# Chunk-attention QKV projections moved into the forgetting-attention loop, one matmul group after every second item

## The chip, the cores and the metric

The kernel runs on the 8 cores of one Trainium2 chip. Each core computes one of the 8 batch elements on its own, with the same program and the same weights; no core talks to another. The time is the device time in microseconds (us) of the slowest core. A core has a matmul engine (TensorE, "PE" in the profile), a vector engine (VectorE, "DVE"), a scalar engine (ScalarE, "ACT"), GpSimd ("POOL", which here only issues the weight loads) and SyncE ("SP", which issues the other transfers). Each engine works through its own list of instructions in order, and waits on semaphores for the others.

## The reference

One layer of a streaming encoder, per batch element 2048 tokens of 1024 channels, in float32:

```python
h = rmsnorm(x, g_mix_pre)
proj = h @ w_in          # fq, fk, fv (8 heads of 64 each), 8 forget-gate logits, cq, ck, cv (8 heads of 64)
y_fox = forgetting_attention(fq, fk, fv, f_logit)      # causal softmax, bias = cumulated log forget gates
y_chk = chunked_relpos_attention(cq, ck, cv, rel_bias) # own chunk of 64 and 8 chunks before, relative bias
y = concat(rmsnorm(y_fox), rmsnorm(y_chk))
x = x + rmsnorm(y @ w_out)
x = x + rmsnorm(memory_cross_attention(rmsnorm(x), mem, ...))   # 4 heads, 256 memory tokens
x = x + rmsnorm(square(relu(rmsnorm(x) @ w_ff1)) @ w_ff2)       # hidden size 4096
```

What matters here: forgetting attention ("FoX") needs fq, fk, fv and the gates; chunk attention needs cq, ck, cv; neither needs the other's.

## The kernel before

The tokens are done in four superblocks of 512 (`I` = 0 to 3, `NSB`). In each, the stages follow one another: the gates and six projections with 1 MB weight slabs (`fq, fk, fv, cq, ck, cv`), at I = 0 also the keys and values of the memory tokens (`mem_kv_prep`), then `attn_group("fox")`, `attn_group("chk")`, output projection, memory attention, and the feed-forward part. Nothing is scheduled by a planner: the order in which the Python code calls `S.add` is the order of the instructions on every engine, and `Sched` adds a semaphore wait wherever a buffer was last written or read by another engine.

**Projections.** A projection is four matmul groups of 8 matmuls, 512 columns each, into one PSUM bank. The banks come in turn from `rotAll` (six banks, 0 to 5). An eviction (`evac`, `evac_q`) copies the bank to SBUF, on ACT and DVE in turn. `evac_q`, for fq and cq, does two halves of 64 partitions with a scale, and after each a DVE `memset` of the 64 opposite partitions.

**FoX attention.** Four head pairs `m`. For each, the items are (key block j, head e), `nj` = 4I+4 key blocks times 2 heads: 8, 16, 24 and 32 items per pair at I = 0, 1, 2, 3. `stage_a` of an item is the QK matmul into a bank of `Spool`, the exponential on ACT (L655) into one of four `pt` tiles, and for the blocks on the diagonal a DVE mask (L659). `stage_b`, three items later (`LOOK = 3`), is the PV matmul into a bank of `Opool`. So PE's order is QK(i), PV(i-3), QK(i+1), PV(i-2) and so on. After item 8 of a pair (7 at I = 0) the normalisation of the pair before it is issued (`norm_pair`, `sq_pair`: four or five ACT instructions, L723, L725, L732, and two on DVE, L727). Chunk attention has the same form, with 16 items per pair (8 at I = 0).

**PSUM.** Eight banks: before, `Spool` has four (0, 1, 2, 7) and `Opool` four (3, 4, 5, 6).

**Weights.** `load_w` issues a DMA on the POOL queue into one of three slabs `wsl` (`NW = 3`); the load waits until PE has done the last matmul that used that slab. At I = 0 the loads come in this order: fq, fk, fv, cq, ck, cv, two of `w_mk`, two of `w_mv`, two of `w_out`.

Of the kernel before, what the change touches and what calls it, by code (L numbers as in the profile page):

```python
# [167 lines left out]
def build(stage=99):  # L168
# [66 lines left out]
    fkT = sb("fkT", [128, 4, S_TOK], BF16)  # L235
    B_fkT = [Buf(f"fkT{t}") for t in range(16)]
    fv = sb("fv", [128, 16, 4, 3, 64], BF16)
    B_fv = [Buf(f"fv{t}") for t in range(16)]
    ckT = sb("ckT", [128, 4, 1024], BF16)
    B_ckT = [Buf(f"ckT{t}") for t in range(8)]  # L240
    cv = sb("cv", [128, 8, 4, 3, 64], BF16)
    B_cv = [Buf(f"cv{t}") for t in range(8)]
# [33 lines left out]
    bank = [(pb[i], B_pb[i]) for i in range(6)] + [(pm, B_pm), (tpf, B_tp)]  # L276
# [71 lines left out]
    def load_w(src_ap):  # L348
        t, b = wsl.next()
        S.add("pool", (lambda e, t=t, src_ap=src_ap: e.dma_start(out=t[:], in_=src_ap)), writes=[b], dma=True)  # L350
        return t, b
# [53 lines left out]
    def mm_group(out_ap, pairs, reads, writes, first=True, last=True):  # L405
        def f(e):
            inst = None
            n = len(pairs)
            for i, (l, r) in enumerate(pairs):
                inst = e.matmul(out_ap, lhsT=l, rhs=r, start=(first and i == 0), stop=(last and i == n - 1))  # L410
            return inst
        S.add("pe", f, reads=reads, writes=writes)

    evac_tog = [0]

    def evac(out_ap, in_ap, reads, writes, scale=None):
        evac_tog[0] ^= 1
        if evac_tog[0]:
            if scale is None:
                S.add("act", (lambda e: e.copy(out=out_ap, in_=in_ap)), reads=reads, writes=writes)  # L420
            else:
                S.add("act", (lambda e: e.mul(out=out_ap, in_=in_ap, mul=scale)), reads=reads, writes=writes)
        else:
            if scale is None:
                S.add("dve", (lambda e: e.tensor_copy(out=out_ap, in_=in_ap)), reads=reads, writes=writes)
            else:
                S.add("dve", (lambda e: e.tensor_scalar(out=out_ap, in0=in_ap, scalar1=scale, scalar2=None, op0=ALU.mult)),
                      reads=reads, writes=writes)
# [94 lines left out]
    B_fq = B_ar[0:8]  # L523
    B_cq = B_ar[8:16]
    B_sq = B_ar[16:20]

    def evac_q(dst, B_dst, cc, bk, bb):
        evac_tog[0] ^= 1
        eng = "act" if evac_tog[0] else "dve"
        for e_ in range(2):  # L530
            h = 2 * cc + e_
            rows = slice(64 * e_, 64 * e_ + 64)
            zrows = slice(64 * (1 - e_), 64 * (1 - e_) + 64)
            if eng == "act":
                S.add("act", (lambda e, h=h, rows=rows: e.mul(out=dst[rows, h, :], in_=bk[rows, :], mul=0.125)),
                      reads=[bb], writes=[B_dst[h]])
            else:
                S.add("dve", (lambda e, h=h, rows=rows: e.tensor_scalar(out=dst[rows, h, :], in0=bk[rows, :], scalar1=0.125,
                                                                         scalar2=None, op0=ALU.mult)),
                      reads=[bb], writes=[B_dst[h]])  # L540
            S.add("dve", (lambda e, h=h, zrows=zrows: e.memset(dst[zrows, h, :], 0.0)), writes=[B_dst[h]])
    Spool = Rot([bank[0], bank[1], bank[2], bank[7]])
    Opool = Rot([bank[3], bank[4], bank[5], bank[6]])

    for I in range(NSB):
# [14 lines left out]
        def cumsum_block():  # L560
            for t in range(4):
                T = 4 * I + t
                fl, flb = fl_tiles[t]
                o0 = 32 + 16 * t
                S.add("pe", (lambda e, fl=fl, o0=o0: (e.matmul(pm[:, o0:o0 + 8], lhsT=tri_f, rhs=fl[:], start=True, stop=True),
                                                        e.matmul(pm[:, o0 + 8:o0 + 16], lhsT=ones_f, rhs=fl[:], start=True, stop=True))[1]),
                      reads=[flb, B_cf32], writes=[B_pm])
                S.add("dve", (lambda e, T=T, o0=o0: e.tensor_tensor(out=c_all[:, T, :], in0=pm[:, o0:o0 + 8], in1=carry[:, T, :], op=ALU.add)),
                      reads=[B_pm, B_carry[T]], writes=[B_c[T]])
                S.add("dve", (lambda e, T=T, o0=o0: e.tensor_tensor(out=carry[:, T + 1, :], in0=pm[:, o0 + 8:o0 + 16], in1=carry[:, T, :], op=ALU.add)),  # L570
                      reads=[B_pm, B_carry[T]], writes=[B_carry[T + 1]])
        groups = [("fq", 0), ("fk", 512), ("fv", 1024), ("cq", 1544), ("ck", 2056), ("cv", 2568)]
        ring0 = (I % 2) * 512
        for name, c0 in groups:
            wt, wb = load_w(w_in_v[:, :, c0:c0 + 512])
            if name in ("fq", "fk", "cq", "ck"):
                for cc in range(4):
                    bk, bb = rotAll.next()
                    mm_group(bk[:, :], [(wt[:, k, cc * 128:(cc + 1) * 128], hT[:, k, :]) for k in range(8)],
                             reads=[wb] + B_hT, writes=[bb])  # L580
                    if name == "fq":
                        evac_q(fq_sb, B_fq, cc, bk, bb)
                    elif name == "cq":
                        evac_q(cq_sb, B_cq, cc, bk, bb)
                    elif name == "fk":
                        evac(fkT[:, cc, tok0:tok0 + 512], bk[:, :], [bb], B_fkT[4 * I:4 * I + 4])
                    else:
                        evac(ckT[:, cc, ring0:ring0 + 512], bk[:, :], [bb], [B_ckT[(4 * I + t) % 8] for t in range(4)])
            else:
                for t in range(4):  # L590
                    T = 4 * I + t
                    bk, bb = rotAll.next()
                    mm_group(bk[:, :], [(hT[:, k, t * 128:(t + 1) * 128], wt[:, k, :]) for k in range(8)],
                             reads=[wb, B_hT[t]], writes=[bb])
                    src = bk[:, :].rearrange("p (m e d) -> p m e d", m=4, e=2, d=64)
                    if name == "fv":
                        evac(fv[:, T, :, 0:3:2, :], src, [bb], [B_fv[T]])
                    else:
                        evac(cv[:, T % 8, :, 0:3:2, :], src, [bb], [B_cv[T % 8]])
            if name == "fq":  # L600
                cumsum_block()
        nj = 4 * I + 4
        bI, bIb = biasI[I % 2], B_biasI[I % 2]
        S.add("dve", (lambda e, bI=bI, nj=nj: e.tensor_tensor(
# [4 lines left out]
        if I == 0:  # L609
            mem_kv_prep()  # L610
        if stage == 2:
            for cc in range(4):
                dump(fq_sb[:, 2 * cc, :], [B_fq[2 * cc]], cc * 128, 512)
                dump(fkT[:, cc, 0:512], B_fkT[0:4], 512 + cc * 128, 512)
            dump(fv[:, 0].rearrange("p a b c -> p (a b c)"), [B_fv[0]], 1024, 768)
            dump(c_all[:].rearrange("p a b -> p (a b)"), B_c[0:4], 1152, 128)
            dump(bI[:].rearrange("p a b -> p (a b)"), [bIb], 1280, 128)
            dump(cv[:, 1].rearrange("p a b c -> p (a b c)"), [B_cv[1]], 1408, 768)
            for cc in range(4):
                dump(cq_sb[:, 2 * cc, :], [B_cq[2 * cc]], 1536 + cc * 64, 512)  # L620
            return finish()
        yT, B_yT = actT.next()

        def attn_group(kind):
            for m in range(4):
# [69 lines left out]
                def stage_b():  # L695
                    idx, e_, Pt, Ptb, n0, n1, vap, vbuf = pend.pop(0)
                    Ot, Otb = Ob[e_]
                    fst = first_seen[e_]
                    first_seen[e_] = False
                    mm_group(Ot[:, n0:n1], [(vap, Pt[:, n0:n1])], reads=[Ptb, vbuf], writes=[Otb],  # L700
                             first=fst, last=(idx == last_idx[e_]))
# [5 lines left out]
                for idx in range(nitems):  # L707
                    stage_a(idx)
                    if idx >= LOOK:
                        stage_b()  # L710
                    if idx == min(DEFER, nitems - 1):
                        while deferred and deferred[0][0] <= G:
                            deferred.pop(0)[1]()
# [39 lines left out]
        deferred = []  # L753
        gcount = [0]
        attn_group("fox")
        if stage == 3:
            while deferred:
                deferred.pop(0)[1]()
            for cc in range(4):
                dump(yT[:, cc, :], B_yT, cc * 128, 512)  # L760
            return finish()
# [137 lines left out]
```

How the kernel before makes its waits and increments, by code:

```python
            def run(e, h):  # L109
                for op in self.ops[e]:
                    for k, v in op.waits:
                        h.wait_ge(sems[k], v)
                    inst = op.fn(h)
                    k, v = op.tok
                    inst.then_inc(sems[k], 16 if op.dma else 1)
                if e == final_wait_eng:
                    for k, v in finals:
                        h.wait_ge(sems[k], v)
```

## Time and profile before

| | |
|---|---|
| median of the runs shown | 1725.14 us (2 runs, 1721.1 to 1729.17) |
| the profiled execution's own time | 1725.65 us |
| its span on the slowest core (core 4) | 1724.0 us; the others 1705.5 to 1722.8 us |
| projections cq, ck, cv (I = 1, 2, 3) | 20.72 us each |
| FoX attention, I = 0, 1, 2, 3 | 22.97, 49.41, 67.14, 86.21 us |
| FoX items, I = 0, 1, 2, 3 | 32, 64, 96, 128 |

All times in the rows are microseconds from the start of the span, on core 4. In a timeline row the first number is the start, the second the time from there to the end of the last instruction of the row, "x" the number of instructions merged, and the bracket the idle time of the engine before it with what ended it. The end of a matmul in such a row includes its way through the array: matmuls of 512 columns start every 0.216 us at full clock while one is shown as 0.38 us long. PEclk is the granted clock of TensorE, 1.00 for 2.4 GHz and 0.50 for 1.2 GHz.

### The profile page before, as it was taken

What the parts mean: (1) busy time and instruction counts of PE and PEld (TensorE: products, weight loads), DVE (VectorE), ACT (ScalarE), POOL (GpSimd) and SP (SyncE); (2) the same over time, 40 slices, a digit from 0 to 9 for tenths busy, and PEclk for the clock granted to TensorE, in tenths of its full rate; (3) what the DMA queues carried; (4) which work ended last, traced back from release to release, by engine and by line L of the source; (5) the groups of instructions that cost most, each with busy time, mean ns of one, the idle gap of its engine ahead of it and who ended that gap; (6) DMA issues with size and microseconds to landing.
All of it is one profiled execution on the core that took longest, in us unless ns stands there. A gap on an engine that the chain in (4) does not pass through costs nothing.

```text
span 1724.0 us, 19169 instructions; the slowest of 8 cores (1705.5 to 1724.0 us)
## 1 busy us (share of the span) xinstructions
PE 1241.0 (72%) x5445; PEld 551.9 (32%) x5552; DVE 573.1 (33%) x1147; ACT 760.5 (44%) x1571; POOL 103.2 (6%) x122
## 2 busy tenths in 40 slices
PE   2765566599586658759688765765978876566996
PEld 1332232244232223324342222332434222232442
DVE  3324334320433443421241244342123113344312
ACT  3128554420258753431117975343112797545311
POOL 1110000011000000001100000000110000000110
PEclk9987688799796669879889866887998988588998
DMA  9993064699880033559975002455997500045795
GB/s 157 171 160 50 25 91 57 98 127 151 165 119 1 1 69 54 82 90 151 165 148 73 1 1 52 71 74 91 153 157 153 82 1 1 1 67 75 108 151 113
DMA packets 138469, 153.27 MB, mean 89 GB/s; under 512 B 10240, under 2 KB 131328, under 8 KB 138240
## 3 DMA queue, kind: packets, MB, share of 16 engines
q0 software_dynamic: 121824, 121.79, 51.2%
q1 hardware_dynamic: 16544, 30.25, 5.8%
q8 instruction: 49, 0.80, 0.2%
q14 instruction: 52, 0.43, 0.1%
HBM read 265.42 MB, written 9.51 MB: 159 GB/s over the span
## 4 chain that ended last, share of the span: by engine, by line
PE 50%; ACT 19%; issue 11%; DVE 10%; DMA 8%; ACTq 1%; DVEq 0%; SPq 0%; POOLq 0%
PE pb L410 43%; ACT pt L655 5%; ACT pt L671 3%; DMA wsl<-w_ff 3%; DMA y<-x 3%; PE tpf L410 3%; PE pm L410 3%; DVE f32p L435 3%; DVE actT L398 2%; PE tpf L393 2%; ACT xn L366 2%; ACT f32p L723 2%; ACT f32p L725 1%; DVE actT L747 1%; DMA wsl<-w_in 1%
## 5 line engine op out<-in xcount | busy, mean ns | idle before, releaser
L410 PE MATMUL pb<-actT,wsl 128*128 128x512 bf16 (+1 forms) x1813 | 429.5, 398 | 27.3 <-DVE actT L398 15.6
L410 PEld LDWEIGHTS pb<-actT,wsl 128*128 128x128 bf16 x1856 | 190.3, 103 | 260.7 <-issue 74.2
L410 PE MATMUL pb<-wsl,actT 128*128 128x512 bf16 x781 | 188.8, 401 | 40.1 <-DVE actT L747 20.4
L393 PE MATMUL tpf<-cbf,xn 128*128 128x128 bf16 x400 | 48.7, 298 | 173.0 <-ACT xn L385 105.7
L410 PE MATMUL pb<-wsl,arena 128*128 128x512 bf16 x749 | 169.3, 379 | 1.0
L840 ACT ACTIVATE f32p<-pb 128x512 f32<-128x512 f32 x128 | 76.4, 597 | 188.8 <-PE pb L410 187.1
L655 ACT ACTIVATE pt<-pb,biasI 128x512 bf16<-128x512 f32 (+2 forms) x240 | 137.3, 652 | 21.1 <-PE pb L410 13.7
L841 DVE TENSOR_TENSOR arena<-f32p 128x512 bf16<-128x512 f32 x128 | 88.6, 692 | 162.0 <-ACT f32p L840 162.0
L410 PEld LDWEIGHTS pb<-wsl,actT 128*128 128x128 bf16 x800 | 81.0, 102 | 148.2 <-issue 64.6
L410 PE MATMUL pb<-pt,fv 128*128 128x512 bf16 (+3 forms) x234 | 87.6, 376 | 27.7 <-ACT pt L655 14.4
L410 PEld LDWEIGHTS pb<-wsl,arena 128*128 128x128 bf16 x768 | 75.1, 98 | 90.6
L410 PE MATMUL pb<-pt,cv 128*128 128x256 bf16 (+3 forms) x161 | 64.3, 415 | 45.5 <-DVE pt L679 27.4
L393 PEld LDWEIGHTS tpf<-cbf,xn 128*128 128x128 bf16 x400 | 37.2, 134 | 186.9 <-issue 186.9
L398 DVE TENSOR_TENSOR actT<-tpf,gcol 128x1024 bf16<-128x1024 bf16 x50 | 61.2, 1223 | 105.0 <-PE tpf L393 105.0
L371 DVE TENSOR_TENSOR stat<-stat 128x1 f32<-128x1 f32 x48 | 7.5, 156 | 263.6 <-ACT pt L366 263.6
L671 ACT ACTIVATE pt<-pb,cch 128x384 bf16<-128x384 f32 (+3 forms) x170 | 82.8, 526 | 27.8 <-PE pb L410 25.5
L350 POOL DMA_DIRECT2D wsl<-w_ff x64 | 55.9, 874 | 593.0 <-PE pb L410 581.1
L366 ACT ACTIVATE pt<-pm 128x512 bf16<-128x512 f32 x4 | 2.4, 597 | 197.7 <-PE tpf L410 197.7
L366 ACT ACTIVATE pt<-pb 128x512 bf16<-128x512 f32 x88 | 51.3, 588 | 83.7 <-PE pb L410 83.7
L410 PE MATMUL pb<-arena,fkT 128*128 128x512 bf16 (+3 forms) x236 | 85.3, 377 | 2.9 <-ACT pt L655 2.1
L410 PE MATMUL pb<-arena,ckT 128*128 128x384 bf16 (+3 forms) x170 | 67.1, 432 | 8.0 <-ACT pt L671 7.3
L439 DVE TENSOR_TENSOR xres<-xres,f32p 128x512 f32<-128x512 f32 x96 | 66.4, 692 | 11.4 <-DVE f32p L435 3.2
(123 smaller groups left out, 1301.4 us busy)
## 6 DMA issues: line engine op xcount, KB each, us to landing
wsl<-w_ff POOLq DMA_DIRECT2D x64, 1024.0 KB, 12.0
wsl<-w_in POOLq DMA_DIRECT2D x24, 1024.0 KB, 14.7
y<-x SPq DMA_DIRECT2D x16, 512.0 KB, 8.6
xres<-x SPq DMA_DIRECT2D x16, 512.0 KB, 7.5
wsl<-w_out POOLq DMA_DIRECT2D x8, 1024.0 KB, 10.8
wsl<-w_mq POOLq DMA_DIRECT2D x8, 1024.0 KB, 11.6
wsl<-w_mo POOLq DMA_DIRECT2D x8, 1024.0 KB, 12.3
out<-xres SPq DMA_DIRECT2D x16, 512.0 KB, 5.5
```

The lines of the kernel that those rows point to most:

```text
L350: S.add("pool", (lambda e, t=t, src_ap=src_ap: e.dma_start(out=t[:], in_=src_ap)), writes=[b], dma=True)
L366: S.add("act", (lambda e, s_ap=s_ap, c=c, jk=jk: e.activation(out=jk, in_=s_ap, func=AF.Square, accum_out=c)), reads=src_bufs, writes=[cb] ...
L393: last = e.transpose(tp[:, c, :], xn[:, c * 128:(c + 1) * 128], ident_bf)
L398: S.add("dve", (lambda e: e.tensor_tensor(out=dst[:, :, col0:col0 + 128], in0=tp, in1=gb_, op=ALU.mult)), reads=[B_tp, B_gc[gname]], write ...
L410: inst = e.matmul(out_ap, lhsT=l, rhs=r, start=(first and i == 0), stop=(last and i == n - 1))
L435: S.add("dve", (lambda e, tmp=tmp, bap=bap, gsl=gsl: e.scalar_tensor_tensor(out=tmp[:], in0=bap, scalar=r, in1=gsl, op0=ALU.mult, op1=ALU. ...
L439: S.add("dve", (lambda e, xs=xs, tmp=tmp: e.tensor_tensor(out=xs, in0=xs, in1=tmp[:], op=ALU.add)), reads=[tb, B_xres[t]], writes=[B_xres[t]])
L655: S.add("act", (lambda e, Pt=Pt, Sb=Sb, n0=n0, n1=n1, j=j, h=h, bI=bI: e.activation(out=Pt[:, n0:n1], in_=Sb[:, n0:n1], func=AF.Exp, bias= ...
L671: S.add("act", (lambda e, Pt=Pt, Sb=Sb, n0=n0, n1=n1, h=h: e.activation(out=Pt[:, n0:n1], in_=Sb[:, n0:n1], func=AF.Exp, bias=cch[:, h:h + ...
L723: S.add("act", (lambda e, rd=rd, Ot=Ot, num=num, den=den: e.activation(out=rd[num, :], in_=Ot[den, :], func=AF.Ln)), reads=[Otb], writes=[ ...
L840: S.add("act", (lambda e, rl=rl, bk=bk: e.activation(out=rl[:], in_=bk[:, :], func=AF.Relu)), reads=[bb], writes=[rlb])
L841: S.add("dve", (lambda e, rl=rl, ffc=ffc: e.tensor_tensor(out=arena[:, ffc, :], in0=rl[:], in1=rl[:], op=ALU.mult)), reads=[rlb], writes=[ ...
```

## The change

The three projections cq, ck and cv leave the projection stage. Their 12 matmul groups per superblock become "fillers". In the FoX loop one filler is issued after every odd item (`idx % 2 == 1`), after that item's `stage_a` and the `stage_b` of the item three before, until the 12 are used up; what is left is issued after the loop (at no I is anything left: 4 fillers fit in a pair at I = 0, 8 at I = 1, 12 at I = 2 and 16 at I = 3). A filler always writes bank 2, and is always evicted by DVE. `Spool` loses bank 2 and has three banks. At I = 0 the memory keys and values are now computed before cq, ck and cv, and their weights are loaded first. The code of a projection is the same as before, wrapped in a function.

```diff
-    def evac_q(dst, B_dst, cc, bk, bb):
+    def evac_q(dst, B_dst, cc, bk, bb, eng=None):
         evac_tog[0] ^= 1
-        eng = "act" if evac_tog[0] else "dve"
+        if eng is None:
+            eng = "act" if evac_tog[0] else "dve"
...
-    Spool = Rot([bank[0], bank[1], bank[2], bank[7]])
+    Spool = Rot([bank[0], bank[1], bank[7]])
     Opool = Rot([bank[3], bank[4], bank[5], bank[6]])
...
-        groups = [("fq", 0), ("fk", 512), ("fv", 1024), ("cq", 1544), ("ck", 2056), ("cv", 2568)]
         ring0 = (I % 2) * 512
-        for name, c0 in groups:
-            wt, wb = load_w(w_in_v[:, :, c0:c0 + 512])
+        wcur = {}
+
+        def proj_unit(name, c0, u, fill, I=I, hT=hT, B_hT=B_hT, tok0=tok0, ring0=ring0, wcur=wcur):
+            if u == 0:
+                wcur[name] = load_w(w_in_v[:, :, c0:c0 + 512])
+            wt, wb = wcur[name]
+            bk, bb = (bank[2] if fill else rotAll.next())
+            eng = "dve" if fill else None
             if name in ("fq", "fk", "cq", "ck"):
...
+        for name, c0 in [("fq", 0), ("fk", 512), ("fv", 1024)]:
+            for u in range(4):
+                proj_unit(name, c0, u, False)
             if name == "fq":
                 cumsum_block()
+        fillers = [(lambda name=name, c0=c0, u=u: proj_unit(name, c0, u, True))
+                   for name, c0 in [("cq", 1544), ("ck", 2056), ("cv", 2568)] for u in range(4)]
...
                     stage_a(idx)
                     if idx >= LOOK:
                         stage_b()
+                    if kind == "fox" and fillers and idx % 2 == 1:
+                        fillers.pop(0)()
...
         attn_group("fox")
+        while fillers:
+            fillers.pop(0)()
```

The first place is PE at the start of FoX attention of superblock 1. In the rows, `pb<-actT,wsl` are matmuls of a projection of the q or k kind, `<-arena,fkT` a QK and `pt,fv` a PV matmul. Before:

```order
L410 MATMUL pb<-actT,wsl 128x512 x64
L410 MATMUL pb<-wsl,actT 128x512 x32
L410 MATMUL pb<-arena,fkT 128x512
L410 MATMUL tpf<-arena,fkT 128x512
L410 MATMUL pb<-arena,fkT 128x512 x2
L410 MATMUL pb<-pt,fv 128x512
L410 MATMUL pb<-arena,fkT 128x512
```

Now:

```order
L410 MATMUL tpf<-arena,fkT 128x512
L410 MATMUL pb<-arena,fkT 128x512
L410 MATMUL pb<-actT,wsl 128x512 x8
L410 MATMUL pb<-arena,fkT 128x512
L410 MATMUL tpf<-arena,fkT 128x512
L410 MATMUL pb<-pt,fv 128x512
L410 MATMUL pb<-actT,wsl 128x512 x8
L410 MATMUL pb<-arena,fkT 128x512
```

The 96 matmuls that stood ahead of the first QK now stand in groups of 8 between the items, with four matmuls of FoX (two QK, two PV) between one group and the next.

The second place is DVE at the same point, with the buffer numbers. `L538` (now `L540`) is a half of `evac_q`, `L541` (now `L543`) its memset, `L659` (now `L672`) the diagonal mask. Before:

```order
L538 TENSOR_SCALAR arena<-pb3 64x512
L541 MEMSET arena 64x512
L425 CAST ckT<-pb5 128x512
L425 CAST ckT<-pb1 128x512
L425 CAST cv<-pb3 128x4x2x64
L425 CAST cv<-pb5 128x4x2x64
L604 TENSOR_TENSOR biasI0<-carry,c_all 128x64
L659 TENSOR_TENSOR pt0<-pt0,cbf 128x128
```

Now:

```order
L615 TENSOR_TENSOR biasI0<-carry,c_all 128x64
L540 TENSOR_SCALAR arena<-pb2 64x512
L543 MEMSET arena 64x512
L540 TENSOR_SCALAR arena<-pb2 64x512
L543 MEMSET arena 64x512
L540 TENSOR_SCALAR arena<-pb2 64x512
L543 MEMSET arena 64x512
L540 TENSOR_SCALAR arena<-pb2 64x512
```

All evictions of cq, ck and cv stand on DVE now, one behind the other, and all read the same bank (`pb2`); the bias of the exponentials stands ahead of them.

## Rows read from the trace of the kernel before

**Rows 1.** The page: busy time (us, share, instructions), and the chain's shares.

```profile
PE 1241.0 (72%) x5445; PEld 551.9 (32%) x5552; DVE 573.1 (33%) x1147; ACT 760.5 (44%) x1571; POOL 103.2 (6%) x122
PE 50%; ACT 19%; issue 11%; DVE 10%; DMA 8%; ACTq 1%; DVEq 0%; SPq 0%; POOLq 0%
```

**Rows 2.** Windows: projections cq, ck, cv (I=1, 2, 3), then FoX (I=0 to 3).

```profile
core 4: us, PE busy (x) PEld busy (x) DVE busy (x) ACT busy (x) POOL busy (x), PEclk, DMA share, GB/s
477.44:498.16 20.72, 20.61 (x96) 9.40 (x97) 9.26 (x16) 4.70 (x8) 2.62 (x3) 1.00 1.08 140
894.08:914.80 20.72, 20.61 (x95) 9.37 (x96) 9.27 (x16) 4.71 (x8) 2.62 (x3) 1.00 1.09 152
1327.64:1348.36 20.72, 20.61 (x96) 9.38 (x96) 9.27 (x16) 4.70 (x8) 2.63 (x3) 1.00 1.10 155
127.47:150.44 22.97, 14.65 (x65) 6.41 (x65) 10.55 (x37) 20.43 (x43) 0.87 (x1) 0.88 0.64 93
498.16:547.57 49.41, 34.88 (x128) 12.46 (x129) 12.15 (x40) 41.95 (x78) 0.88 (x1) 0.83 0.24 33
914.80:981.94 67.14, 52.72 (x191) 16.09 (x192) 12.19 (x40) 60.52 (x110) 0.87 (x1) 0.92 0.18 26
1348.36:1434.57 86.21, 70.25 (x253) 21.32 (x256) 12.22 (x40) 79.12 (x142) 0.87 (x1) 0.92 0.13 20
```

**Rows 3.** Timeline of ACT in FoX: start, us, engine, line, operation.

```profile
512.10 1.88 ACT L655 ACTIVATE pt<-pb,biasI 128x512 bf16<-128x512 f32 x3
...
929.98 1.84 ACT L655 ACTIVATE pt<-pb,biasI 128x512 bf16<-128x512 f32 x3 [1.13 <-PE pb L410]
...
1349.61 0.69 ACT L655 ACTIVATE pt<-pb,biasI 128x512 bf16<-128x512 f32 x1 [2.14 <-DVE biasI L604]
...
1362.16 2.01 ACT L655 ACTIVATE pt<-pb,biasI 128x512 bf16<-128x512 f32 x3
```

**Rows 4.** Timeline, I=1: evictions of cq and cv, and one diagonal mask.

```profile
485.41 0.68 DVE L538 TENSOR_SCALAR arena<-pb 64x512 bf16<-64x512 f32 x1
...
486.85 0.69 DVE L538 TENSOR_SCALAR arena<-pb 64x512 bf16<-64x512 f32 x1
...
491.25 7.07 PE L410 MATMUL pb<-wsl,actT 128*128 128x512 bf16 x31
...
494.97 0.69 DVE L425 CAST cv<-pb 128x512 bf16<-128x512 f32 x1 [2.70 <-PE pb L410]
...
504.75 0.23 DVE L659 TENSOR_TENSOR pt<-pt,cbf 128x128 bf16<-128x128 bf16 x1 [5.50 <-ACT pt L655]
505.12 0.38 PE L410 MATMUL pb<-pt,fv 128*128 128x512 bf16 x1 [0.37 <-DVE pt L659]
```

**Rows 5.** Timeline of I=0 from fv to FoX.

```profile
62.35 0.93 SPq L323 DMA_DIRECT2D xres<-rb  x1
66.62 0.58 ACT L420 CAST fv<-pb 128x512 bf16<-128x512 f32 x1 [2.87 <-PE pb L410]
...
91.91 1.06 ACT L366 ACTIVATE xn<-xres 128x1024 bf16<-128x1024 f32 x1
...
100.36 1.22 DVE L327 TENSOR_TENSOR xres<-xres,cch 128x1024 f32<-128x1024 f32 x1
100.59 7.07 PE L410 MATMUL pb<-actT,wsl 128*128 128x256 bf16 x48 [1.48 <-DVE actT L398]
...
108.07 1.91 PE L410 MATMUL pb<-actT,wsl 128*128 128x256 bf16 x16 [0.41 <-ACT kmT L420]
...
120.14 1.44 PE L410 MATMUL pb<-wsl,actT 128*128 128x512 bf16 x3 [8.44 <-DMA wsl<-w_mv]
```

**Rows 6.** The chain of waits in order of time: start, us, what.

```profile
106.46 13.45 DMA wsl<-w_mv
```

**Rows 7.** The page's DMA issues: engine, count, KB each, us to landing.

```profile
xres<-rb SPq DMA_DIRECT2D x2, 512.0 KB, 17.8
```

**Rows 8.** A normalisation stall at I=3, PE's timeline.

```profile
1377.02 0.43 PE L410 MATMUL pm<-pt,fv 128*128 128x512 bf16 x1 [2.79 <-ACT pt L655]
```

**Rows 9.** The window right after it, columns as in rows 2.

```profile
1378.00:1380.00 2.00, 2.00 (x6) 0.71 (x5) 0.00 (x0) 2.00 (x5) 0.00 (x0) 0.50 0.00 0
```

More of the change, by code:

```diff
@@ L414, in build, with evac @@
     evac_tog = [0]
-    def evac(out_ap, in_ap, reads, writes, scale=None):
+    def evac(out_ap, in_ap, reads, writes, scale=None, eng=None):
         evac_tog[0] ^= 1
-        if evac_tog[0]:
+        use_act = evac_tog[0] if eng is None else (eng == "act")
+        if use_act:
             if scale is None:
@@ L571, in cumsum_block @@
                       reads=[B_pm, B_carry[T]], writes=[B_carry[T + 1]])
-        groups = [("fq", 0), ("fk", 512), ("fv", 1024), ("cq", 1544), ("ck", 2056), ("cv", 2568)]
         ring0 = (I % 2) * 512
-        for name, c0 in groups:
-            wt, wb = load_w(w_in_v[:, :, c0:c0 + 512])
-            if name in ("fq", "fk", "cq", "ck"):
[L577 to L588, printed above, removed]
-            else:
[L590 to L599, printed above, removed]
@@ new lines, in build @@
+        wcur = {}
[5 more added lines that the diff above has]
+            eng = "dve" if fill else None
+            if name in ("fq", "fk", "cq", "ck"):
+                cc = u
+                mm_group(bk[:, :], [(wt[:, k, cc * 128:(cc + 1) * 128], hT[:, k, :]) for k in range(8)],
+                         reads=[wb] + B_hT, writes=[bb])
+                if name == "fq":
+                    evac_q(fq_sb, B_fq, cc, bk, bb, eng=eng)
+                elif name == "cq":
+                    evac_q(cq_sb, B_cq, cc, bk, bb, eng=eng)
+                elif name == "fk":
+                    evac(fkT[:, cc, tok0:tok0 + 512], bk[:, :], [bb], B_fkT[4 * I:4 * I + 4], eng=eng)
+                else:
+                    evac(ckT[:, cc, ring0:ring0 + 512], bk[:, :], [bb], [B_ckT[(4 * I + t) % 8] for t in range(4)], eng=eng)
+            else:
+                t = u
+                T = 4 * I + t
+                mm_group(bk[:, :], [(hT[:, k, t * 128:(t + 1) * 128], wt[:, k, :]) for k in range(8)],
+                         reads=[wb, B_hT[t]], writes=[bb])
+                src = bk[:, :].rearrange("p (m e d) -> p m e d", m=4, e=2, d=64)
+                if name == "fv":
+                    evac(fv[:, T, :, 0:3:2, :], src, [bb], [B_fv[T]], eng=eng)
+                else:
+                    evac(cv[:, T % 8, :, 0:3:2, :], src, [bb], [B_cv[T % 8]], eng=eng)
@@ L755, in build @@
         attn_group("fox")
+        while fillers:
+            fillers.pop(0)()
         if stage == 3:
```

## The prediction

> **What bounds the kernel now.** I read the page's busy times and the chain first. PE is busy for 72% of the span, ACT for 44%, and the chain that ends last is half PE [rows 1]. That says only that the stages differ, so the second view is the windows of the two stages that the change joins [rows 2]. In the three windows of cq, ck and cv PE is busy 20.61 of 20.72 us: bound by PE, 96 matmuls at 20.72/96 = 0.216 us. In FoX attention ACT is busy 20.43 of 22.97, 41.95 of 49.41, 60.52 of 67.14 and 79.12 of 86.21 us, and PE has room. The third view, ACT's timeline [rows 3], gives the pace of FoX: 22 exponentials of 512 columns from 1349.61 to 1362.16 us are 0.570 us each. PE needs two matmuls for an item, 0.43 us. So an item leaves PE 0.14 us free, and a pair of items 0.28 us; one filler is 8 matmuls, 1.73 us. This is the point of the whole working: the fillers are not spread over the slack of all of FoX, they come one every two items, where the slack is a sixth of what each needs. For 24 items PE, not ACT, sets the pace, and what counts is how closely PE can be fed there.
>
> **A filler and its bank.** All fillers use bank 2, so a filler waits until DVE has emptied the bank of the one before. The steps come from the eviction rows [rows 4]. The second group of cv starts at 491.25 + 8 x 0.216 = 492.98, and its eviction on DVE at 494.97: 1.99 us after the group's start, 0.26 us after its last column went in. A DVE eviction of cq is two halves with a memset between: from 485.41 to 486.85 + 0.69 = 487.54 is 2.13 us. From a DVE end to the PE instruction that waited for it: 504.75 + 0.23 = 504.98 to 505.12, 0.14 us. So after a cq filler the next one starts 1.99 + 2.13 + 0.14 = 4.26 us after its start. In between PE has 1.73 us of filler and four matmuls of FoX, 0.86 us: it stands idle for 1.67 us. For ck and cv the eviction is 0.69 us: 1.99 + 0.69 + 0.14 = 2.82 us from start to start, against 2.59 us of work, idle 0.23 us. Twelve fillers: two QKs first (0.43), four steps of 4.26 (behind cq's), seven of 2.82, and the last 1.73: **38.9 us** for 24 items and all twelve projections.
>
> **Against what, superblock by superblock.** Before, the clock starts at the first matmul of cq.
> - I = 1: the exponential of item 8 of the second pair, the first that no filler precedes any more, starts at 512.10 + 2 x 0.57 = 513.24 [rows 3], 35.8 us after 477.44. Now at 38.9 + 0.5 (QK and semaphore) = 39.4: +3.6. The drain at the end of the first pair hides in the bank wait.
> - I = 2: the 24 items are the first pair. Before, the next pair's first exponential is at 929.98, 35.9 us after 894.08. Now 38.9, 0.4 for the last PVs, 0.5: 39.8, +3.9.
> - I = 3: item 24 of the first pair. Before at 1362.16 + 2 x 0.57 = 1363.30, 35.7 us after 1327.64. Now 39.4, +3.7.
>
> Together **+11.2 us**. Low end: if the bank wait costs a cq step one us less than I take, 4 x 3 = 12 us less, -1. High end +15, if the masks of the diagonal blocks, which share DVE with the evictions, hold each of them up for one mask (0.23 us) more.
>
> **Superblock 0.** Here two chains move [rows 5 to 7]. After fv the memory's norm starts on ACT right behind the last fv eviction, 66.62 + 0.58 = 67.2 instead of 91.91; the first matmul of the memory keys follows 8.7 us later (100.59 - 91.91), at 75.9. The relative-bias chain on DVE, which held the evictions of the keys, waits now for its transfer: 62.35 + 17.8 = 80.2; from its start at 100.36 to the release of the last two key groups at 108.07 were 7.7 us, so 87.9, and these end at 89.9. The second slab of `w_mv` is issued 5.9 us after the first key matmul, at 81.8, and lands 13.45 later, at 95.2; PE needs 127.47 - 120.14 = 7.3 us from there: FoX starts at 102.5, 25 us early. Then 38.9 us of fillers. The cq slab waits for a key slab (89.9) and lands about 104, which adds some 1 us; ck and cv are issued near 101 and 103 and land before fillers 5 and 9 (102.5 + 17.9 and + 29) need them. What is left is the fourth pair, a quarter of FoX (22.97/4 = 5.7), with about 1 us of normalisation in ACT's way: 102.5 + 1 + 38.9 + 1 + 5.7 = 149.1, against 150.44. **-1 us**. I bound it by -9 (transfers land as soon as asked, and the relative-bias chain does not hold the keys) and +6 (cq, ck and cv each land a few us late). The POOL queue carries nothing but these loads, so no other load is held up by the new order; `w_out` has the whole of chunk attention to land.
>
> **Three banks for QK.** QK(i) now waits for the exponential i-3, where before PV(i-4), already done, was all that stood ahead. In the steady state that is free: QK takes 0.38 us of the two periods (1.14 us) that ACT still has work for. It is not free after a normalisation: PE stood 2.79 us, the clock fell to 0.50, and PE then sets the pace while it catches up [rows 8, 9]. It has one QK more to do at that point, 0.43 us at that clock. Nine such stalls in FoX (three in each of I = 1, 2, 3): up to 3.9 us. In chunk attention there are 16, with the QK there 128 to 256 columns, some 0.2 us: up to 3.2. Between 0 and 8 I take **+4**, the FoX part, since chunk attention spends much of each pair waiting on DVE and ACT anyhow.
>
> ACT loses the evictions of half the chunk projections, 4.7 us per superblock, all hidden under PE before; nothing. The memsets and evictions on DVE are the same number; DVE is nearly idle in FoX (12 of 49 us), so their only price is the bank. The projection stage's fq, fk, fv are as before.
>
> **Sum.** 1725.65 + 11.2 - 1 + 4 = **1740 us**, against the profiled execution's own time, which lies 0.5 us over the median of the runs, 1725.14. That is +0.8%. I call 2% (34.5 us) what a measurement of this kernel tells from no change.
>
> **Rivals.**
> 1. *The fillers keep PE full.* If the bank wait did not bind, a step would be 2.59 us throughout: 0.43 + 11 x 2.59 + 1.73 = 30.7 us instead of 38.9, 8.2 less in each superblock: 1740 - 33 = 1707. For it speaks PE's room in FoX; against it the code: one bank, and the rows of its eviction. The Trainium skill, Perfetto Trace Analysis, section Optimization Strategy, says that stages with different busiest engines may gain from being interleaved. By that rule alone this would be the outcome. The same page, section Matmuls, asks that independent matmul groups rotate through different PSUM banks so that an eviction lies beside the next group's matmuls, and before this change the groups did so. Chance 0.11.
> 2. *All projections vanish into FoX's slack.* 3 x 20.72 = 62 us less, 1663. It would need the slack where the fillers are; 24 items have 24 x 0.14 = 3.4 us of it. Chance 0.03.
> 3. *Superblock 0 gains its 25 us in good part.* If the weights land early and the relative-bias chain is out of the way, -9 there, and the banks cost nothing: 1740 - 8 - 4 = 1728. Chance 0.14.
> 4. *Slower: the clock falls while PE waits for bank 2.* In the cq steps PE works 2.59 of 4.26 us, 61%. If the granted clock went to 0.50 there, the 2.59 us would be 5.2, of which the 1.67 of idle time gives nothing back, since the bank is only free after the filler: +2.6 per step, 16 steps: +42, 1782. It decides once about eight of the sixteen steps are run at half clock (1740 + 21 = 1761). For it: the clock fell after the 2.79 us stall [rows 8, 9]. Against: FoX at I = 0, with PE 64% busy on average, still had 0.88, and at I = 2 and 3 it is 0.92 with PE 79 and 81% busy, stalls included [rows 2]; the gaps here are 1.67 us, shorter than the stall. Chance 0.10.
>
> The forecast keeps 0.62; its own range is 1725.65 - 1 - 9 + 0 = 1716 to 1725.65 + 15 + 6 + 8 = 1755. That range holds rival 3 as well. I leave out rivals 1, 2 and 4, and some of the forecast's own chance: 1716 to 1756. Faster by over 2% (under 1691) is rival 2 and a corner of rival 1: 0.04. Slower by over 2% (over 1760) is rival 4: 0.10. Within 2%: 0.86.
>
> **What would show it.** In the changed kernel's trace: filler groups (8 matmuls into bank 2) that start 4.2 to 4.3 us apart after cq's and 2.8 after the others, with PE idle before each and ended by DVE's `evac_q` line; ACT busy for well under half of that stretch; the stretch from the first QK to the end of filler 12 near 39 us; granted clock 1.00 in it. At I = 0 FoX starts near 102 us and ends near 149. After each normalisation a QK waits for ACT. Wrong would be: fillers 2.6 us apart (rival 1), or a clock of 0.50 among them (rival 4), or a superblock 0 that ends FoX before 143 us.

## The result, and the profile after

The changed kernel takes 1741.18 us (median of 11 runs), the kernel before 1727.08 us in the runs beside it. The ratio is 1.0103 with a 95% interval of 1.0084 to 1.0122: about 1% slower, within the 2% band. The prediction was 1740 us, range 1716 to 1756. By the ratio the change costs about 18 us (14.5 to 21), by the two medians 14. The profiled execution took 1738.31 us, its slowest core (again core 4) 1736.7 us. Some executions of most kernels ran at a lower clock on one die or both and are left out of every ratio, while the medians hold them, save for `fine` in the table below, where half of the executions were such and the time is the median of the others.

The page's busy times (columns as in [rows 1]) say hardly anything:

```profile
PE 1242.7 (72%) x5445; PEld 550.7 (32%) x5552; DVE 594.4 (34%) x1179; ACT 747.7 (43%) x1539; POOL 103.2 (6%) x122
PE 53%; ACT 17%; DVE 12%; issue 11%; DMA 5%; ACTq 1%; DVEq 0%; SPq 0%; another core or an unknown queue 0%; POOLq 0%
```

PE does the same work. ACT has lost 13 us and DVE gained 21, the evictions that moved. In the chain DVE rose from 10 to 12%. The windows that answer to [rows 2] show where the time is. They are I = 1, 2, 3 from the first QK, where cq used to begin, to the end of FoX; the fourth window is the filler stretch of I = 1 alone:

```profile
core 4: us, PE busy (x) PEld busy (x) DVE busy (x) ACT busy (x) POOL busy (x), PEclk, DMA share, GB/s
478.51:552.26 73.75, 54.61 (x222) 21.31 (x225) 26.66 (x64) 43.16 (x78) 3.49 (x4) 0.91 0.43 66
898.05:991.03 92.98, 71.91 (x285) 25.79 (x288) 27.02 (x64) 62.01 (x110) 3.50 (x4) 0.94 0.31 49
1335.35:1447.46 112.11, 91.11 (x347) 31.25 (x352) 26.98 (x64) 81.11 (x142) 3.50 (x4) 0.94 0.27 41
478.51:517.71 39.20, 30.75 (x139) 12.88 (x141) 16.43 (x33) 13.91 (x24) 2.62 (x3) 1.00 0.64 96
```

Before, projections and FoX together were 20.72 + 49.41 = 70.13, 87.86 and 106.93 us [rows 2]. So +3.6, +5.1 and +5.2 us. In the filler stretch ACT is busy 13.91 of 39.20 us and PE 30.75: neither engine is full; something between them is waited for. PE's timeline of I = 1 names it:

```profile
478.94 1.89 PE L410 MATMUL pb<-actT,wsl 128*128 128x512 bf16 x8
480.67 0.38 PE L410 MATMUL pb<-arena,fkT 128*128 128x512 bf16 x1
480.88 0.38 PE L410 MATMUL tpf<-arena,fkT 128*128 128x512 bf16 x1
481.10 0.38 PE L410 MATMUL pb<-pt,fv 128*128 128x512 bf16 x1
483.21 1.89 PE L410 MATMUL pb<-actT,wsl 128*128 128x512 bf16 x8 [1.74 <-DVE arena L540]
484.94 0.38 PE L410 MATMUL pb<-arena,fkT 128*128 128x512 bf16 x1
485.15 0.38 PE L410 MATMUL pb<-pt,fv 128*128 128x512 bf16 x1
485.37 0.38 PE L410 MATMUL pb<-arena,fkT 128*128 128x512 bf16 x1
485.58 0.38 PE L410 MATMUL pb<-pt,fv 128*128 128x512 bf16 x1
487.48 1.89 PE L410 MATMUL pb<-actT,wsl 128*128 128x512 bf16 x8 [1.52 <-DVE arena L540]
...
491.75 1.89 PE L410 MATMUL pb<-actT,wsl 128*128 128x512 bf16 x7 [1.52 <-DVE arena L540]
...
496.02 1.89 PE L410 MATMUL pb<-actT,wsl 128*128 128x512 bf16 x8 [1.52 <-DVE arena L540]
```

Read the starts of the filler rows (x8; in the one with x7 a record is missing): 478.94, 483.21, 487.48, 491.75, 496.02. The cq fillers stand 4.27 us apart, and the idle time before each ends with DVE's `L540`, a half of `evac_q`. DVE and ACT in one of these steps:

```profile
485.21 0.68 DVE L540 TENSOR_SCALAR arena<-pb 64x512 bf16<-64x512 f32 x1 [1.42 <-PE pb L410]
485.47 1.27 ACT L668 ACTIVATE pt<-pb,biasI 128x512 bf16<-128x512 f32 x2 [3.06 <-PE pb L410]
486.13 0.48 DVE L543 MEMSET arena<- 64x512 bf16 x1 [0.23 <-DVE arena L540]
486.64 0.69 DVE L540 TENSOR_SCALAR arena<-pb 64x512 bf16<-64x512 f32 x1
```

The memset and its wait stand between the two halves, and PE gets the bank at 487.48, 0.15 us after the second half's end (487.33). ACT, which set the pace of FoX before, stands idle for 3.0 to 3.1 us in each of these steps.

Superblock 0: FoX begins at 107.2 and ends at 152.75 us, against 127.47 and 150.44 before, with a start-up that was 1.0 us later. POOL, DVE and PE there:

```profile
80.42 1.22 DVE L327 TENSOR_TENSOR xres<-xres,cch 128x1024 f32<-128x1024 f32 x1 [3.92 <-DMA xres<-rb]
83.03 0.87 POOL L350 DMA_DIRECT2D wsl<-w_mv  x1 [12.34 <-PE pb L410]
91.56 3.48 PE L410 MATMUL pb<-actT,wsl 128*128 128x256 bf16 x16 [7.33 <-ACT kmT L421]
100.36 7.03 PE L410 MATMUL pb<-wsl,actT 128*128 128x512 bf16 x24 [3.59 <-DMA wsl<-w_mv]
```

The chain of waits has the transfer itself (start, us from issue to landing):

```profile
83.03 17.09 DMA wsl<-w_mv
```

The relative-bias chain waits for its transfer at 80.42 and holds the key evictions, so PE stands 7.33 us; then it waits for `w_mv`, which took 17.09 us to land.

### The profile page after: what moved, and what is told of

The parts are those of the page before. It is cut to its first block, busy times and chain, and to the rows that moved or that the text cites. A ratio compares the mean times of both kernels' runs of the same rounds, so it can differ in the third digit from the quotient of the medians.

```text
span 1736.7 us, 19160 instructions; the slowest of 8 cores (1730.4 to 1736.7 us)
## 1 busy us (share of the span) xinstructions
PE 1242.7 (72%) x5445; PEld 550.7 (32%) x5552; DVE 594.4 (34%) x1179; ACT 747.7 (43%) x1539; POOL 103.2 (6%) x122
## 4 chain that ended last, share of the span: by engine, by line
PE 53%; ACT 17%; DVE 12%; issue 11%; DMA 5%; ACTq 1%; DVEq 0%; SPq 0%; another core or an unknown queue 0%; POOLq 0%
PE pb L410 45%; ACT pt L684 4%; PE tpf L410 3%; ACT pt L668 3%; DMA y<-x 3%; PE pm L410 3%; DVE f32p L436 3%; DVE actT L398 2%; PE tpf L393 2%; ACT xn L366 2%; ACT f32p L738 2%; DMA wsl<-w_ff 2%; DVE arena L540 2%; ACT f32p L740 1%; DMA wsl<-w_mv 1%
## 5 line engine op out<-in xcount | busy, mean ns | idle before, releaser
L410 PE MATMUL pb<-actT,wsl 128*128 128x512 bf16 (+1 forms) x1809 | 438.6, 402 | 59.2 <-DVE arena L540 26.3
L668 ACT ACTIVATE pt<-pb,biasI 128x512 bf16<-128x512 f32 (+3 forms) x213 | 125.5, 631 | 71.0 <-PE pb L410 68.3
L410 PEld LDWEIGHTS pb<-wsl,actT 128*128 128x128 bf16 x800 | 79.4, 101 | 147.2 <-issue 65.7
L410 PEld LDWEIGHTS pb<-wsl,arena 128*128 128x128 bf16 x768 | 75.2, 98 | 90.6
L410 PE MATMUL pb<-arena,ckT 128*128 128x512 bf16 (+3 forms) x148 | 60.5, 428 | 41.7 <-ACT pt L684 33.7
L410 PE MATMUL pb<-arena,fkT 128*128 128x512 bf16 (+3 forms) x211 | 77.6, 376 | 15.8 <-ACT pt L668 15.0
L668 ACT ACTIVATE pt<-tpf,biasI 128x512 bf16<-128x512 f32 (+3 forms) x107 | 67.9, 635 | 44.8 <-PE tpf L410 34.5
L684 ACT ACTIVATE pt<-pb,cch 128x256 bf16<-128x256 f32 (+3 forms) x149 | 74.7, 530 | 26.7 <-PE pb L410 24.6
L410 PE MATMUL pb<-pt,cv 128*128 128x384 bf16 (+3 forms) x163 | 66.2, 421 | 9.2 <-DVE pt L698 3.6
```

Source lines behind the costliest of these rows:

```text
L668: S.add("act", (lambda e, Pt=Pt, Sb=Sb, n0=n0, n1=n1, j=j, h=h, bI=bI: e.activation(out=Pt[:, n0:n1], in_=Sb[:, n0:n1], func=AF.Exp, bias= ...
L684: S.add("act", (lambda e, Pt=Pt, Sb=Sb, n0=n0, n1=n1, h=h: e.activation(out=Pt[:, n0:n1], in_=Sb[:, n0:n1], func=AF.Exp, bias=cch[:, h:h + ...
```

## The experiments

Theory A: the loss is each filler's wait for the one bank 2; the three S banks cost little. Rivals: C, the three banks are the loss; D, it is PE's added work as such. All kernels ran beside the kernel before; times are medians, ratios are to the kernel before on the same chip. For the table below I cut each profile (its slowest core) at the last fv matmul and the last FoX matmul of a superblock. A record can be missing at a cut, so a number is good to about 0.5 us as a reading. As a measure of the kernel it is worth less: the eight cores of one profiled execution differ by up to 9 us at I = 0 (75.3 to 84.6 us before, counted from the end of the last fv eviction) and by up to about 3 us at I = 1 to 3, so differences at I = 0 say little, and where a small difference matters the mean of the eight cores is given beside it.

| kernel | time, us | ratio, 95% interval | fv to end of FoX, I = 0, 1, 2, 3 |
|---|---|---|---|
| before | | 1 | 83.0, 70.8, 88.5, 107.6 |
| changed | 1741.2 | 1.0103 (1.0084 to 1.0122) | 84.3, 74.4, 93.6, 112.8 |
| spool3 | 1725.9 | 1.0016 (0.9996 to 1.0036) | 83.3, 72.8, 89.5, 109.6 |
| evict_first | 1729.0 | 1.0036 (1.0017 to 1.0056) | 79.4, 72.0, 91.9, 110.0 |
| rotate | 1704.2 | 0.988 (0.9852 to 0.9908) | 74.5, 65.8, 85.3, 104.3 |
| spread | 1715.8 | 0.9956 (0.9936 to 0.9975) | 81.8, 68.8, 85.8, 107.1 |
| mem_first | 1725.3 | 0.9986 (0.996 to 1.0012) | 86.6, 70.5, 89.0, 107.6 |
| norm_fill | 1689.7 | 0.9802 (0.9776 to 0.9828) | 74.2, 61.8, 79.7, 100.0 |
| fine | 1689.6 | 0.9806 (0.9775 to 0.9836) | 83.1, 66.5, 75.2, 95.7 |
| both | 1686.4 | 0.9782 (0.9757 to 0.9807) | 77.1, 65.6, 76.3, 91.4 |
| mix | 1678.4 | 0.9707 (0.9678 to 0.9736) | 72.8, 61.3, 74.0, 90.8 |

**spool3**: the banks alone, on the kernel before.

```diff
-    Spool = Rot([bank[0], bank[1], bank[2], bank[7]])
+    Spool = Rot([bank[0], bank[1], bank[7]])
```

> The kernel before with one edit: Spool has three banks (0, 1, 7), bank 2 is no longer used for QK; no fillers. Theory A (the loss is the fillers' wait for bank 2, the three banks cost little): the traces put the FoX stretches behind the last filler at -0.4, +1.0 and +1.2 us and chunk attention at about 0, so 0 to +3 us against the kernel before. Rival C (the three banks are the main loss): +8 us or more, and QK waits for ACT all through FoX. My prediction had +4.

Measured +0.16%, some 3 us, with an interval from -0.7 to +6 us. The FoX stretches are 5.3 us longer together on the slowest core, but only 1.2 us in the mean of the eight cores, and the mean span of the cores did not change (1713.7 us both times). Rival C falls: the banks are at most a third of the loss.

**evict_first**: the bank's two reads ahead of the memsets, on the changed kernel.

```diff
-            S.add("dve", (lambda e, h=h, zrows=zrows: e.memset(dst[zrows, h, :], 0.0)), writes=[B_dst[h]])
+            if eng == "act":
+                S.add("dve", (lambda e, h=h, zrows=zrows: e.memset(dst[zrows, h, :], 0.0)), writes=[B_dst[h]])
+        if eng == "dve":
+            for e_ in range(2):
+                h = 2 * cc + e_
+                zrows = slice(64 * (1 - e_), 64 * (1 - e_) + 64)
+                S.add("dve", (lambda e, h=h, zrows=zrows: e.memset(dst[zrows, h, :], 0.0)), writes=[B_dst[h]])
```

> The changed kernel with one edit: evac_q on DVE does both halves of the bank first and the two memsets behind them. Bank 2 is free one memset and one wait (0.48 + 0.24 us) earlier. Theory A (a cq filler waits for DVE to empty bank 2): cq steps fall from 4.27 to about 3.5 us, 16 steps, so 11 to 13 us less than the changed kernel, about 1728, level with the kernel before. Rival C (three banks) and rival D (PE's added work alone): the steps may shrink but the time stays within 3 us of 1741.

Measured 1729.0, 12 us less than the changed kernel. The fillers of I = 1:

```profile
470.01 1.89 PE L410 MATMUL pb<-actT,wsl 128*128 128x512 bf16 x8
473.56 1.89 PE L410 MATMUL pb<-actT,wsl 128*128 128x512 bf16 x8 [1.01 <-DVE arena L540]
477.12 1.89 PE L410 MATMUL pb<-actT,wsl 128*128 128x512 bf16 x8 [0.80 <-DVE arena L540]
```

The step is 3.55 us, 0.72 less, which is the memset and its wait; sixteen steps are 11.5 us. No work was taken away, only put behind: rival D falls for this part. The kernel is still not faster than the one before (1.0036).

**rotate**: fillers take the next S bank, of four.

```diff
-            bk, bb = (bank[2] if fill else rotAll.next())
+            bk, bb = (Spool.next() if fill else rotAll.next())
...
-    Spool = Rot([bank[0], bank[1], bank[7]])
+    Spool = Rot([bank[0], bank[1], bank[2], bank[7]])
```

> The changed kernel with one edit: Spool has its four banks again, and fillers take the next bank of Spool instead of always bank 2. Theory A: no filler waits for its bank, steps are about 2.6 us throughout, 12 fillers in 30.7 us instead of 39; 8 us less in each superblock, 30 to 34 us less than the changed kernel, about 1709. Rival C gives the same sign but only what the fourth bank is worth (up to 8 us), with steps still 4.27. If FoX were held by something else in the filler stretch (ACT, masks on DVE), the steps would stay over 3 us and the gain under 15.

Measured 1704.2, 37 us less than the changed kernel and 1.2% less than the kernel before. The fillers of I = 1 now stand 2.1 to 3.0 us apart, 2.57 in the mean (the prediction's first rival has 2.59), and no idle time of PE precedes any of them; the first four:

```profile
472.44 1.89 PE L410 MATMUL pb<-actT,wsl 128*128 128x512 bf16 x8
474.81 1.89 PE L410 MATMUL tpf<-actT,wsl 128*128 128x512 bf16 x8
477.57 1.89 PE L410 MATMUL pb<-actT,wsl 128*128 128x512 bf16 x8
480.45 1.89 PE L410 MATMUL pb<-actT,wsl 128*128 128x512 bf16 x8
```

Theory A is shown from both sides: with the wait made shorter the loss shrinks, without it there is none. The edit also gives QK its fourth bank back, which by `spool3` is worth at most 6 of the 37 us. The time is close to what the prediction's first rival gave for a full PE, 1707. The matmuls, evictions and items are those of the changed kernel: the choice of the bank alone, two lines, decides the sign.

**spread**: fillers further apart, bank 2 and three S banks kept.

```diff
-                    if kind == "fox" and fillers and idx % 2 == 1:
+                    icount[0] += 1
+                    if kind == "fox" and fillers and icount[0] % (2, 5, 8, 10)[I] == 0:
```

> The changed kernel with one edit: one filler after every 2, 5, 8 and 10 items at I = 0, 1, 2, 3 (counted over all head pairs) instead of after every second item. Bank 2 and the three S banks as in the changed kernel. Theory A with its second half (PE's slack in FoX is 0.14 us an item and some 2.8 us at each normalisation, and was only used for 24 items): the bank wait is hidden at I = 1, 2, 3, and of the 3 x 20.7 us of projections the slack of 64, 96 and 128 items hides most: 40 to 15 us less than the kernel before at I = 1 to 3, so about 1695 (range 1680 to 1710). Rival D (FoX has no usable slack, since a filler delays the next QK and ACT starves): no better than 1728.

A miss. Measured 1715.8: better than the changed kernel, but 20 us short of what I expected and outside the range of 1680 to 1710, though better than the 1728 of rival D. No filler waits for its bank at I = 1 to 3 any more, and yet I = 3 with 10 items to a filler gained almost nothing over the kernel before (107.1 against 107.6). A filler at I = 3, in the middle of exponentials that nothing else disturbs:

```profile
1322.83 0.38 PE L410 MATMUL pb<-pt,fv 128*128 128x512 bf16 x1
1322.89 1.32 ACT L668 ACTIVATE pt<-pb,biasI 128x512 bf16<-128x512 f32 x2
1323.04 1.89 PE L410 MATMUL pb<-actT,wsl 128*128 128x512 bf16 x8
1324.77 0.38 PE L410 MATMUL tpf<-arena,fkT 128*128 128x512 bf16 x1
...
1325.30 0.69 ACT L668 ACTIVATE pt<-tpf,biasI 128x512 bf16<-128x512 f32 x1 [1.09 <-PE tpf L410]
```

When the filler starts, ACT has two exponentials left, to 1324.21; the next QK cannot start before 1324.77. ACT stands idle for 1.09 us, and in a loop that ACT bounds idle time of ACT is never won back. PE's slack is there (0.14 us an item), but it can't be saved up: QK runs at most three items ahead. So a part of my theory was wrong, and new theories were put beside it.

**norm_fill**: `rotate`, with nine fillers early and one after item 9 of pairs 2, 3 and 4.

```diff
-                    if kind == "fox" and fillers and idx % 2 == 1:
+                    if kind == "fox" and fillers:
+                        keep = (3 - m) if I > 0 else 0
+                        if m > 0 and I > 0 and idx == 9:
+                            fillers.pop(0)()
+                        elif idx % 2 == 1 and idx < 8 + 100 * (m == 0 or I == 0) and len(fillers) > keep + (m > 0 and I > 0):
+                            fillers.pop(0)()
```

> The kernel 'rotate' (fillers take the next of four S banks) with the fillers placed otherwise at I = 1, 2, 3: nine early, after every odd item, and one after item 9 of the second, third and fourth head pair, just where PE stands idle behind the normalisation. Theory E (a whole filler, 1.73 us, is free only where PE stands idle longer than that, in the 2.8 us stall, and costs nearly its full length elsewhere): 9 fillers become free, 9 x 1.7 = 15 us less than 'rotate', and the clock stays up over the stall, another 0 to 9 us: 1680 to 1690. Rival F (the stall is no free place, since QK and PV behind it are late too): within 5 us of 'rotate', 1704.

Measured 1689.7, 14.5 less than `rotate`, at the upper end of what was expected. A stall at I = 3:

```profile
1337.93 1.89 PE L410 MATMUL pb<-wsl,actT 128*128 128x512 bf16 x8
1337.99 0.74 ACT L668 ACTIVATE pt<-tpf,biasI 128x512 bf16<-128x512 f32 x1
1338.76 0.59 ACT L742 ACTIVATE f32p<-pb 64x512 f32<-64x512 f32 x1
...
1341.42 1.26 ACT L668 ACTIVATE pt<-pb,biasI 128x512 bf16<-128x512 f32 x2
...
1342.26 0.38 PE L410 MATMUL pb<-arena,fkT 128*128 128x512 bf16 x1 [1.57 <-ACT pt L668]
...
1343.92 0.63 PE L410 MATMUL pm<-pt,fv 128*128 128x512 bf16 x1
```

The filler runs under the normalisation, and PE's idle time behind it is 1.57 us instead of 2.79 [rows 8]. The first matmuls after the stall are shown 0.38 us long, as at full clock, but those from 1343.92 on 0.63 us. The windows (columns as in [rows 2]) say the same: the clock fell here too, only later.

```profile
1342.26:1343.60 1.34, 1.05 (x5) 0.42 (x6) 0.70 (x2) 1.34 (x3) 0.00 (x0) 1.00 0.00 0
1344.00:1346.00 2.00, 2.00 (x6) 0.68 (x5) 0.00 (x0) 1.70 (x4) 0.00 (x0) 0.50 0.00 0
```

Of the nine normalisation stalls of FoX at I = 1, 2 and 3, all nine have the granted clock at 0.50 during or behind them in the kernel before and in `rotate` (2.79 to 3.50 us of idle PE each), and five of nine in `norm_fill` (1.57 to 2.20 us): the three at I = 1 and two at I = 3, but none at I = 2, where the window of the whole stretch has a granted clock of 1.00, against 0.94 before. How much of the 14.5 us is the hidden fillers and how much the clock was not separated.

**fine**: pieces of two matmuls.

```diff
+        def mm_pieces(out_ap, pairs, reads, writes):
+            for i0 in range(0, 8, 2):
+                mm_group(out_ap, pairs[i0:i0 + 2], reads=reads, writes=writes, first=(i0 == 0), last=(i0 == 6))
...
+                            per, offs = {1: (5, (0, 1, 2, 3)), 2: (8, (0, 1, 3, 4)), 3: (10, (0, 2, 4, 6))}[I]
+                            if icount[0] % per in offs:
+                                piece()
```

> The kernel 'spread' with evac_q's halves ahead of its memsets, and each filler cut into four pieces of two matmuls (0.43 us), issued one after an item: per filler 5, 8 and 10 items at I = 1, 2, 3, the pieces on items 0 1 2 3, 0 1 3 4 and 0 2 4 6 of these; at I = 0 whole fillers after odd items. Theory G (the spread fillers did not hide because one is longer than the about 1.1 us of exponentials that ACT has queued, so ACT starves, and an ACT-bound loop never gets that back): pieces of 0.43 us fit, and at I = 2 and 3 nearly all of the 20.7 us hides: FoX and projections there 12 to 20 us shorter than before, at I = 1 5 to 10; total about 1685 (1675 to 1695). Rival H (PE's slack is gone for another reason, for example PE's own work sets the pace in FoX): like 'spread', 1710 to 1716.

Ratio 0.9806, against 0.9956 of `spread`, with the same number of items to a filler (this kernel has `evict_first`'s order too, which can't be the cause at I = 1 to 3, where `spread`'s fillers waited for no bank). Superblocks 1, 2, 3 are 4.3, 13.3 and 11.9 us shorter than before. Pieces at I = 3:

```profile
1312.28 0.59 PE L410 MATMUL pb<-actT,wsl 128*128 128x512 bf16 x2
1312.71 0.38 PE L410 MATMUL tpf<-arena,fkT 128*128 128x512 bf16 x1
1312.93 0.38 PE L410 MATMUL pb<-pt,fv 128*128 128x512 bf16 x1
...
1313.24 0.69 ACT L708 ACTIVATE pt<-tpf,biasI 128x512 bf16<-128x512 f32 x1
...
1313.83 1.40 ACT L708 ACTIVATE pt<-pb,biasI 128x512 bf16<-128x512 f32 x2
```

Nothing of the 1.09 us is left before these exponentials. Theory G holds at I = 2 and 3. At I = 1, where four of five items carry a piece and PE needs 0.86 us for such an item against ACT's 0.57, the whole fillers of `norm_fill` do better (61.8 against 66.5).

**mem_first**: the order of superblock 0 alone, on the kernel before.

```diff
         for name, c0 in groups:
+            if name == "cq":
...
+                if I == 0:
+                    mem_kv_prep()
             wt, wb = load_w(w_in_v[:, :, c0:c0 + 512])
...
-        if I == 0:
-            mem_kv_prep()
```

The bias of the exponentials is computed ahead of cq as well, as in the changed kernel.

> The kernel before with one edit: at I = 0 the memory keys and values are computed before cq, ck and cv; no fillers, four S banks. It has only the new order of superblock 0. By my step for superblock 0: the key and value slabs wait for each other as in the changed kernel, FoX would start at 102.5 + 20.7 us of projections, less what their loads are late: 124 to 132 against 127.5, so -4 to +5 us against the kernel before. If the order costs more than 5 us, the +1.3 us found in superblock 0 is the order's and not the fillers'.

Ratio 0.9986, an interval across 1. In its profile superblock 0's stretch is 86.6 against 83.0 us, and 3.5 us longer in the mean of the eight cores, inside what was expected (-4 to +5); but the cores of one kernel differ by more than that, and the mean span of the cores is 0.6 us shorter. What the order alone is worth stays open within about 7 us below and 2 above.

**both**: pieces, and whole fillers in the stalls.

```diff
+                            if m == 0:
+                                offs += [second + o for o in early]
+                            elif idx == 9:
+                                for _ in range(4):
+                                    piece()
+                            if idx in offs:
+                                piece()
```

> Both placements together: bank 2 for fillers, evac_q's halves ahead of its memsets; at I = 1, 2, 3 one whole filler after item 9 of the second to fourth head pair, and the nine others in pieces of two matmuls, three groups in the first pair and two in each other. If the two hidings are independent (idle time in the normalisation stall, and 0.14 us of slack an item), little of the 3 x 20.7 us is left: FoX with projections at I = 1, 2, 3 within 5 us of FoX alone before (49.4, 67.1, 86.2 us), so 15 us or more less each, and superblock 0 near 0: 1665 to 1675. If they draw on the same slack (the clock and the catch-up after each stall), it stays at 1685 to 1690 like either alone.

A miss: 1686.4, where 1665 to 1675 was expected if the two were independent. Only I = 3 gained over `fine` (91.4 against 95.7); I = 1 and 2 stayed within about 1 us. (At I = 0 the two kernels have the same code, so 77.1 against 83.1 is no gain: it is the spread between cores.) What I = 1 and 2 wait for in it was not followed further.

**mix**: I = 0 and 1 as in `norm_fill`, I = 2 and 3 as in `both`; `Spool` is set per superblock.

```diff
+        Spool = Spool4 if I < 2 else Spool3
```

> The best placement found for each superblock, in one kernel: I = 0 and 1 as in 'norm_fill' (four rotating S banks, whole fillers; at I = 1 nine early and three in the normalisation stalls), I = 2 and 3 as in 'both' (three S banks, bank 2 for pieces of two matmuls and three whole fillers). If the stretches of cq, ck, cv and FoX add up as measured alone (74.2 + 61.8 + 76.3 + 91.4 = 303.7 us against 349.9 before), 46 us less than before: about 1678 (1673 to 1683). If it comes out at 1686 or more, the stretches' differences between kernels were not the placement's.

Measured 1678.4 with 1678 expected: the stretches add, to within the 5 us by which their sum here (298.9) is below the expected 303.7. It is the best version of the study, ratio 0.9707 (0.9678 to 0.9736), faster than both kernels.

## Why the prediction was right, step by step

- **A filler and its bank.** Forecast steps 4.26 and 2.82 us, measured 4.27 and, after ck's first, 2.83 without masks beside it and up to 2.90 with them. Twelve fillers: 38.9 forecast, 39.20 measured. `evict_first` and `rotate` show that it is this wait that turns the sign.
- **Superblocks 1 to 3.** Forecast +3.6, +3.9, +3.7 for the fillers and up to 3.9 for the banks, 15.1 together; measured +3.6, +5.1, +5.2, 13.9 together (15.0 in the mean of the eight cores). The sum came out better than its parts: the banks cost about 2 of it in `spool3`'s mean, so the fillers cost 12 to 13 and not 11.2. The filler stretch was 0.3 us longer than forecast in each superblock; where the rest lies, about 1 us in all, stays open.
- **Three banks.** Forecast +4, between 0 and 8; `spool3` +3 (-0.7 to +6), and nothing in the mean span of the cores. The term lies inside its bounds and is probably too high. After a normalisation stall the changed kernel's first PE instruction is now a QK (`<-arena,fkT`), as forecast, behind the same 2.79 us as in [rows 8]; PE's timeline at I = 3:

```profile
1388.69 0.59 PE L410 MATMUL pb<-arena,fkT 128*128 128x512 bf16 x1 [2.79 <-ACT pt L668]
```

- **Superblock 0.** Forecast -1, measured +1.3. FoX started 20 us early, not 25: the second slab of `w_mv` was issued at 83.03 and not 81.8, and landed 17.1 us after its issue instead of 13.45. The bias chain, started at 80.42, released the last key groups at 91.56, 11.1 us later and not 7.7, but the slab came later still. FoX's 20 us came to nothing, since cq, ck and cv, which before lay ahead of it, now lie in it. The bound of -9 to +6 held, and the difference is smaller than that between the cores of one kernel.
- **The rest of the kernel.** Costed at nothing. It came out about 2.5 us shorter on core 4, but 3.9 us longer in the mean of the eight cores, and in `evict_first`, where it is nearly the same code, 5 us shorter again: such differences lie between any two profiles. So the hit to about 1 us is in part luck. The forecast was +14.4 us on a profiled execution of 1725.65 us; the ratio gives +18 on about 1723.4 us.
- **DVE.** The prediction says that memsets and evictions on DVE keep their number. They don't: DVE executes 8 more evictions per superblock (16 to 24 instructions of these kinds), about 5 us each time. It cost nothing beside the bank wait, as DVE has room, so the error did not reach the sum.
- **Rival 1** (full PE, 1707) did not happen, for the reason given; made to happen, it gave 1704, with the fourth bank back. By the Trainium skill (Perfetto Trace Analysis, section Matmuls) groups should rotate through banks; `rotate` agrees, with 37 us. **Rival 2** rightly failed: slack did not lie where the fillers were. **Rival 3**: superblock 0 did not gain. **Rival 4**: the granted clock was 1.00 in the filler stretch, idle gaps of 1.5 us and all. Its price was wrong in the prediction: the four matmuls of FoX, 1.72 us at half clock, would still have fitted into the bank wait (2.53 us from the last filler column on), so a step would have grown by the filler's 1.73 us and not 2.6, 28 us in all, not 42.
- What I had not seen: that PE's slack can't be saved up. It did not touch the forecast, since the 24 items were PE's anyway, but it was the step on which my repair `spread` missed.

## What to carry to other kernels

In this kernel work put between the items of a loop that another engine bounds was free only in pieces shorter than what that engine had queued: count the queued instructions (here two or three exponentials, 1.1 to 1.7 us) and not the mean idle share. Longer pieces belong in stalls that are there anyway, such as the one behind a normalisation; but the two placements together (`both`) brought less than their sum, so each has to be measured where it is used. And follow the buffer of the added work through its eviction, instruction by instruction: one dedicated PSUM bank instead of rotating ones made 2% of difference and the sign of this change, and the memset between that bank's two reads was a third of that.

## What the runs showed of the hardware

- TensorE's granted clock stayed at 1.00 (2.4 GHz) through the filler steps of the changed kernel, with 1.5 to 2.0 us idle in every 4.27.
- It was at 0.50 (1.2 GHz) during or behind each of the nine normalisation stalls of FoX at I = 1 to 3 in the kernel before, with 2.79 to 3.49 us of idle PE each. With a filler in the stall and 1.57 to 2.20 us idle it still fell in five of nine, in the stall shown above 1.3 us after the matmuls had begun again. So the length of the idle time alone does not tell here whether the clock falls: with 1.57 us it fell at I = 3 and did not at I = 2.
- DVE began to empty a bank 0.26 us after the last column of the group went in, and PE began 0.14 to 0.15 us after DVE's end. These two, with the eviction rows, gave the step of 4.26 us that was measured as 4.27.
